# A decoder layer on eight cores: first loads cut in halves, and the memory mean by VectorE adds and one matmul

**Profiler page.** One profiled execution on the slowest core, in us unless ns is written; L12 is line 12 of the kernel. 1 busy time (PEld: TensorE's weight loads), 2 busy tenths in 40 slices (PEclk: granted clock), 3 DMA queues, 4 the chain that ended last, 5 costly groups with the idle time before them and its releaser, 6 DMA issues.

```text
span 468.4 us, 5415 instructions; the slowest of 8 cores (456.3 to 468.4 us)
## 1 busy us (share of the span) xinstructions
PE 433.3 (93%) x2112; PEld 354.6 (76%) x2112; DVE 305.6 (65%) x335; ACT 261.8 (56%) x300; POOL 0.2 (0%) x4
## 2 busy tenths in 40 slices
PE   1999999999999999999999799998895999997994
PEld 0888788778777878897887577787674888877883
DVE  2992335477734544896834966988646599888692
ACT  4952484435553555553635559758455687667661
POOL 0000000000000000000000000000000000000000
PEclk9999999999999999999999799999998999998998
DMA  7960147241100032134317469698938799999931
GB/s 201 314 198 0 43 137 225 85 141 52 45 1 0 1 114 74 46 106 146 127 45 228 141 203 317 181 352 275 327 86 323 243 326 326 344 339 339 350 156 45
DMA packets 18488, 82.01 MB, mean 175 GB/s; under 512 B 2432, under 2 KB 2688, under 8 KB 14112
## 3 DMA queue, kind: packets, MB, share of 16 engines
q1 hardware_dynamic: 18464, 81.68, 53.4%
HBM read 80.68 MB, written 0.52 MB: 173 GB/s over the span
## 4 chain that ended last, share of the span: by engine, by line
PE 68%; DMA 11%; DVE 11%; ACT 5%; issue 3%; DVEq 0%; SPq 0%; ACTq 0%
PE ps L615 19%; PE ps L597 12%; PE ps L865 9%; PE ps L731 7%; DMA w_raw<-weights_in 7%; PE ps L908 7%; PE ps L646 5%; DMA w2a_raw<-weights_in 4%; PE ps L679 4%; DVE w_lo L1198 3%; PE ps L664 2%; ACT w_hi L951 2%; PE ps L687 2%; DVE e L1294 1%; DVE wx_lo L1198 1%
## 5 line engine op out<-in xcount | busy, mean ns | idle before, releaser
L1198 DVE TENSOR_TENSOR w_lo<-w_raw,w_hi 128x1024 fp32r<-128x1024 f32 x61 | 72.8, 1222 | 47.4 <-ACT w_hi L951 47.0
L951 ACT ACTIVATE w_hi<-w_raw 128x1024 fp32r<-128x1024 f32 x61 | 62.1, 1050 | 15.4 <-DMA w_raw<-weights_in 15.4
L1203 DVE TENSOR_TENSOR w2a<-w2a_raw,w2a 128x2048 fp32r<-128x2048 f32 x16 | 36.5, 2289 | 11.5 <-ACT w2a L956 11.5
L615 PE MATMUL ps<-w_hi,n_hi 128*128 128x512 f32 x112 | 36.7, 408 | 0.0
L615 PE MATMUL ps<-w_hi,n_lo 128*128 128x512 f32 x112 | 34.9, 392 | 0.0
L615 PE MATMUL ps<-w_lo,n_hi 128*128 128x512 f32 x112 | 34.8, 391 | 0.0
L956 ACT ACTIVATE w2a<-w2a_raw 128x2048 fp32r<-128x2048 f32 x16 | 30.4, 1916 | 7.5 <-DMA w2a_raw<-weights_in 7.5
L597 PE MATMUL ps<-n_hi,w_hi 128*128 128x512 f32 (+1 forms) x128 | 29.5, 372 | 0.0
L597 PE MATMUL ps<-n_hi,w_lo 128*128 128x512 f32 (+1 forms) x128 | 28.2, 362 | 0.0
L597 PE MATMUL ps<-n_lo,w_hi 128*128 128x512 f32 (+1 forms) x128 | 28.2, 362 | 0.0
L1291 DVE SCALAR_TENSOR_TENSOR e<-z,e 128x1024 f32<-128x1024 f32 x8 | 9.8, 1226 | 24.2 <-ACT e L1040 24.2
(11 more groups left out here) (228 smaller groups left out, 856.9 us busy)
## 6 DMA issues: line engine op xcount, KB each, us to landing
w_raw<-weights_in SPq DMA_DIRECT2D x61, 512.0 KB, 6.1
w2a_raw<-weights_in SPq DMA_DIRECT2D x16, 1024.0 KB, 15.0
w2c_raw<-weights_in SPq DMA_DIRECT2D x9, 1024.0 KB, 16.8
w2b_raw<-weights_in SPq DMA_DIRECT2D x8, 1024.0 KB, 16.5
wx_raw<-weights_in SPq DMA_DIRECT2D x11, 512.0 KB, 8.9
x_f<-x_t_in SPq DMA_DIRECT2D x8, 512.0 KB, 12.6
gain_r<-gain_rows_in SPq DMA_DIRECT2D x3, 512.0 KB, 9.1
mem_f<-mem_t_in SPq DMA_DIRECT2D x1, 1024.0 KB, 6.2
```

The lines of the kernel that those rows point to most:

```text
L615: ins = pe.matmul(to, a(j * per_unit + m), w[:, blk(m, HALF)], start=(j == 0 and n == 0 and m == 0), stop=(u == units[-1] and n == 2 and m ...
L951: act.activation(hi, raw, ACT.Copy).then_inc(w_rounded, 1)
L1198: dve.tensor_tensor(lo, raw, hi.bitcast(F32), ALU.subtract).then_inc(w_rest, 1)
L1203: dve.tensor_tensor(lo, raw, hi.bitcast(F32), ALU.subtract).then_inc(w2_rest, 1)
```

**Timings so far.**

- time, median of 3 runs: 472.99 us (470.85 to 478.8)
- the profiled execution, own time: 470.21 us
- its span on the slowest core: 468.4 us (cores 456.3 to 468.4)
- busy: PE, PEld, DVE, ACT: 93%, 76%, 65%, 56%
- DMA: 82.01 MB, mean 175 GB/s
- chain that ended last, by engine: PE 68%; DMA 11%; DVE 11%; ACT 5%; issue 3%

**Task.**

```python
h = x
n = _rmsnorm(h, g_mix[l])
proj = n @ w_in[l]                      # q_A k_A v_A q_B k_B v_B gate_A gate_B
o_a = dilated attention (8 heads, rotary);  o_b = stick-breaking attention (8 heads)
mixed = sigmoid(gate_a) * (o_a @ w_up_a[l]) + sigmoid(gate_b) * (o_b @ w_up_b[l])
h = h + mixed @ w_out[l]
h = h + _memory_attention(_rmsnorm(h, g_mem_q[l]), _rmsnorm(mem, g_mem_kv[l]),
                          w_q_mem[l], w_kv_mem[l], w_o_mem[l])
h = h + _swiglu(_rmsnorm(h, g_ffn[l]), w_ffn_gate[l], w_ffn_up[l], w_ffn_down[l])
return _rmsnorm(h, g_final)

def _rmsnorm(x, g):
    y = x * lax.rsqrt(jnp.mean(x * x, axis=-1, keepdims=True) + RMS_EPS)
    return y * g
```

**Patch.** At the start, x block 0 and weight unit 0 are each loaded and split in two halves of 512 columns, in the order w first half, x first half, x second half, x block 1, w second half. For block 0 TensorE goes through the first four banks with all three parts, then the last two; each half has semaphores of its own. The second half of weight unit 0, which only block 1 uses, is rounded behind block 1's own rounding. For the memory mean, VectorE adds the eight blocks of squares into one in three steps (1024, 512 and 256 columns), and TensorE multiplies the one block that is left. The diff, without the declarations of the semaphores:

```diff
@@ -549,7 +552,12 @@
                     for a, b in ((0, 8), (8, 0)):
                         sp.dma_start(to[head + a:head + a + 8, :], of[head + b:head + b + 8, :]).then_inc(swap_in[n % 2], 16)
 
-            for k in range(KT):
+            sp.dma_start(w_raw[:, 0, 0:HALF], weights[0][:, 0:HALF]).then_inc(first_w_in, 16)
+            sp.dma_start(x_f[:, 0, 0:HALF], x_t[0][:, 0:HALF]).then_inc(first_x_in, 16)
+            sp.dma_start(x_f[:, 0, HALF:T], x_t[0][:, HALF:T]).then_inc(x_in[0], 16)
+            sp.dma_start(x_f[:, 1, :], x_t[1]).then_inc(x_in[1], 16)
+            sp.dma_start(w_raw[:, 0, HALF:], weights[0][:, HALF:]).then_inc(w_in[0], 16)
+            for k in range(2, KT):
                 sp.dma_start(x_f[:, k, :], x_t[k]).then_inc(x_in[k], 16)
                 if k % 2 == 0:
                     load(k // 2)
@@ -718,10 +726,19 @@
                         block_means()
                     order = [(g, n) for g in range(VB_FIRST) for n in range(3)] if last else [
                         (g, n) for n in range(3) for g in range(VB_FIRST)]
-                    pe.wait_ge(w_rounded, u + 1)
+                    if k == 0:
+                        order = [(g, n) for some in (range(4), range(4, VB_FIRST)) for n in range(3) for g in some]
+                        pe.wait_ge(first_w_hi, 1)
+                    else:
+                        pe.wait_ge(w_rounded, u + 1)
                     for g, n in order:
                         a, w = parts[n]
-                        if g == 0:
+                        if k == 0:
+                            if g == 0:
+                                pe.wait_ge((first_x_hi, first_x_lo, first_w_lo)[n], 1)
+                            elif g == 4 and n < 2:
+                                pe.wait_ge((x_hi, x_lo)[n], 1)
+                        elif g == 0:
                             if n == 0:
                                 pe.wait_ge(x_hi, k + 1)
                             elif n == 1:
@@ -771,11 +788,9 @@
                 to = bank_of(g)
                 if name == "mmean":
 
-                    pe.wait_ge(mem_sq_s, 1)
+                    pe.wait_ge(mem_sum_s, 1)
                     open_bank(g)
-                    for k in range(KT):
-                        ins = pe.matmul(to[:, 0:NM], mean_w[:], mem_sq[:, k, :], start=(k == 0), stop=(k == KT - 1))
-                    ins.then_inc(group_full, 1)
+                    pe.matmul(to[:, 0:NM], mean_w[:], mem_sq[:, 0, :], start=True, stop=True).then_inc(group_full, 1)
                 elif name == "mk":
                     if g == G_MK[0]:
                         pe.wait_ge(mem_hi_s, 1)
@@ -957,15 +972,27 @@
 
             def split_x(k):
 
-                act.wait_ge(x_in[k], 16)
-                act.activation(n_hi[:, k, :], x_f[:, k, :], ACT.Copy, scale=gain[:, KT + k:KT + k + 1]).then_inc(x_hi, 1)
-                if k % 2 == 0:
+                g = gain[:, KT + k:KT + k + 1]
+                if k == 0:
+                    act.wait_ge(first_w_in, 16)
+                    act.activation(w_hi[:, 0, 0:HALF], w_raw[:, 0, 0:HALF], ACT.Copy).then_inc(first_w_hi, 1)
+                    act.wait_ge(const_in, 16)
+                    act.wait_ge(first_x_in, 16)
+                    act.activation(n_hi[:, 0, 0:HALF], x_f[:, 0, 0:HALF], ACT.Copy, scale=g).then_inc(first_x_hi, 1)
+                    act.wait_ge(x_in[0], 16)
+                    act.activation(n_hi[:, 0, HALF:T], x_f[:, 0, HALF:T], ACT.Copy, scale=g).then_inc(x_hi, 1)
+                else:
+                    act.wait_ge(x_in[k], 16)
+                    act.activation(n_hi[:, k, :], x_f[:, k, :], ACT.Copy, scale=g).then_inc(x_hi, 1)
+                if k == 1:
+                    act.wait_ge(w_in[0], 16)
+                    act.activation(w_hi[:, 0, HALF:], w_raw[:, 0, HALF:], ACT.Copy).then_inc(w_rounded, 1)
+                elif k and k % 2 == 0:
                     round_w(k // 2)
                 if k >= 2:
                     act.wait_ge(x_sum, k)
                 act.activation(sq[:, k % 2, :], x_f[:, k, :], ACT.Square).then_inc(x_sq, 1)
 
-            act.wait_ge(const_in, 16)
             for k in range(KT):
                 split_x(k)
             def mem_squares():
@@ -1202,12 +1229,29 @@
                 dve.wait_ge(w2_rounded, v + 1)
                 dve.tensor_tensor(lo, raw, hi.bitcast(F32), ALU.subtract).then_inc(w2_rest, 1)
 
+            def x_rest(k, at):
+                return dve.scalar_tensor_tensor(n_lo[:, k, at], x_f[:, k, at], gain[:, KT + k:KT + k + 1],
+                                                n_hi[:, k, at].bitcast(F32), ALU.mult, ALU.subtract)
+
+            def first_w_rest(at):
+                return dve.tensor_tensor(w_lo[:, 0, at], w_raw[:, 0, at], w_hi[:, 0, at].bitcast(F32), ALU.subtract)
+
             dve.wait_ge(const_in, 16)
             for k in range(KT):
+                if k == 0:
+                    dve.wait_ge(first_x_hi, 1)
+                    x_rest(0, slice(0, HALF)).then_inc(first_x_lo, 1)
+                    dve.wait_ge(first_w_hi, 1)
+                    first_w_rest(slice(0, HALF)).then_inc(first_w_lo, 1)
+                    dve.wait_ge(x_hi, 1)
+                    x_rest(0, slice(HALF, T)).then_inc(x_lo, 1)
+                    continue
                 dve.wait_ge(x_hi, k + 1)
-                dve.scalar_tensor_tensor(n_lo[:, k, :], x_f[:, k, :], gain[:, KT + k:KT + k + 1],
-                                         n_hi[:, k, :].bitcast(F32), ALU.mult, ALU.subtract).then_inc(x_lo, 1)
-                if k % 2 == 0:
+                x_rest(k, slice(0, T)).then_inc(x_lo, 1)
+                if k == 1:
+                    dve.wait_ge(w_rounded, 1)
+                    first_w_rest(slice(HALF, UNIT)).then_inc(w_rest, 1)
+                elif k % 2 == 0:
                     rest(k // 2)
                 if k:
                     dve.wait_ge(x_sq, k + 1)
@@ -1339,6 +1383,12 @@
                 dve.wait_ge(group_full, g + 1)
                 dve.wait_ge(x_r, 1)
                 dve.tensor_tensor(to, src, r, ALU.mult).then_inc(frees(g), 1)
+
+            def mem_sums():
+                dve.wait_ge(mem_sq_s, 1)
+                step(dve.tensor_tensor(mem_sq[:, 0:4, :], mem_sq[:, 0:4, :], mem_sq[:, 4:8, :], ALU.add))
+                step(dve.tensor_tensor(mem_sq[:, 0:2, :], mem_sq[:, 0:2, :], mem_sq[:, 2:4, :], ALU.add))
+                dve.tensor_tensor(mem_sq[:, 0, :], mem_sq[:, 0, :], mem_sq[:, 1, :], ALU.add).then_inc(mem_sum_s, 1)
 
             def mem_normalised():
                 dve.wait_ge(mem_r_s, 1)
@@ -1437,6 +1487,8 @@
                 i = WEIGHTS_IN.get(s)
                 if i is not None and i >= HEADS:
                     inverse(i)
+                if s == G_KA[3][1]:
+                    mem_sums()
                 if s == G_GATE[2]:
                     mem_normalised()
                 for u in SPLITS.get(s, ()):
```

More of the change, by code:

```diff
@@ L413, in build @@
         x_in = [sem(f"x{k}_in") for k in range(KT)]
+        first_w_in, first_x_in, first_w_hi, first_x_hi, first_w_lo, first_x_lo = (
+            sem("first_w_in"), sem("first_x_in"), sem("first_w_hi"), sem("first_x_hi"), sem("first_w_lo"), sem("first_x_lo"))
         own_in, row_in = sem("own_in"), [sem(f"row{n}_in") for n in range(3)]
@@ L421, in build @@
         consts_set = sem("consts_set")
+        mem_sum_s = sem("mem_sum_s")
         mem_sq_s, mem_r_s, mem_n_s, mem_hi_s, mem_lo_s = (
```

**Predicted.** The prediction took the chain of waits to run through TensorE or what TensorE waits for, at the start and the memory mean: 2.8 + 3.2 - 0.5 = 5.5 us off about 472.5 us gives 467 us, range 463.4 to 470.8.

**After the run.** The kernel now needs 0.82% less time.

The changed kernel is faster by 0.8%: the ratio of its time to that of the kernel before is 0.9918, 95% interval 0.9894 to 0.9943, which is 3.9 us (2.7 to 5.0) of 473 us. Put on the 472.99 us of before, that is 469.1 us. The profiled execution took 465.4 us with a span of 463.3 us on its slowest core.

A forecast was written before the change was run, and what follows sets the result against it.

The forecast's parts named there:

- 3.2 us off TensorE: At the memory mean: of TensorE's 3.72 us on 16 matmul records, two remain, about 0.45 us, so 3.2 us go.
- 2.3 us of adds for VectorE: Ahead of the memory mean: three VectorE adds, 1.23 us for the first, about 2.3 us in all, fit into idle time.
- 0.4 us of delay for the weight rest: Behind the adds at the memory mean: the weight rest moves by about 0.4 us, its unit being wanted only later.
- the weight transfer in the chain: Behind the memory mean: released by TensorE's use of an older unit, so it moves too; no separate size given.
- the forecast's strongest counter-argument: Earlier requests lengthen contended weight transfers, adds hold back weight rests: both gains go, 2 us added, 475 us.
- The 0.5 us taken off for waits that do not move: Whole kernel: 0.5 us subtracted from the gains for waits on transfers or on VectorE that do not move.
- the term of 2.8 us: At the start: first matmul needs 512 KB instead of 1 MB, estimated 2.8 us earlier, moving the whole block sweep.
- the landing of one transfer of 512 KB: At the start: the 512 KB the first matmul needs with halves was taken to have landed near 6.9 us.
- the forecast's 7.6 us: At the start: first matmul at about 7.6 us, from landing near 6.9 us plus one half rounding, about 0.6 us.
- Behind the first matmul the forecast held: In the block sweep: second block wanted at about 13.5 us, after the second weight half should be rounded.

**Why the forecast was right in direction and half of it too large.**

**The outcome and its cause.** The change took 0.8% off (ratio 0.9918, 0.9894 to 0.9943; 3.9 us). Nearly all of it is the memory mean: with that part alone the cores ended 3.1 us earlier on average (457.6 against 460.8 us, error 0.3, ratio 0.993), and with the halved start alone 0.4 us earlier (460.3 us, error 0.4, ratio 0.999); together 3.5 us. The forecast was 467 us, a gain of 1.2%; the ratio on the 472.99 us of before gives 469.1 us, inside the forecast range, with two thirds of the forecast gain.

**Right: the memory mean.** The forecast took 3.2 us off TensorE, 2.3 us of adds for VectorE in time that it had idle, and 0.4 us of delay for the weight rest behind them. Measured: TensorE came 3.0 us sooner to the work behind (0.54 us instead of 3.55 us, alike on all eight cores), the adds took 1.21 + 0.69 + 0.42 = 2.32 us and ended at 238.6 us, before TensorE got there at 239.04 us, and the weight rest began 0.42 us later (238.53 against 238.11 us), 0.2 us of which is that this core as a whole was later there; TensorE did not wait for it. It also said that the weight transfer in the chain would move along, since TensorE's use of an older unit releases it: it started 2.85 us earlier, and it was not longer, as the forecast's strongest counter-argument had it, but shorter (5.92 against 6.75 us). The 0.5 us taken off for waits that do not move was not needed: 3.1 us (error 0.3) arrived at the end.

**Wrong: the start.** The step that failed is the term of 2.8 us: with halves the first matmul, which began at 10.50 us, was to begin at about 7.6 us, since half the bytes would have landed at 6.9 us and half a rounding would follow. On the average of eight cores and of two traces each, the first matmul began at 8.73 us with halves (9.16 and 8.29) and at 9.48 us without (9.64 and 9.32): 0.75 us earlier, not 2.8. Two errors make up the difference of about 2.1 us:

- About 1.0 us was the base. 10.50 us was the latest of the eight cores of one execution; the mean over both traces is 9.48 us. The start of a core is not a fixed number but a draw: with the same halves it ran from 6.9 to 11.5 us.
- About 1.1 us was the landing, which the transfers queued behind delay. The forecast took the landing of one transfer of 512 KB for that of two transfers of 256 KB. The one transfer landed at 6.67 and 6.50 us on average in the two traces with the old start, the second of the two halves at 8.18 and 7.29 us, in both traces 2.2 us behind the first half. By then 1031 and 1000 kB had been moved on average, of which the two halves are 524 kB. With the later transfers issued only after that landing, it came at 6.14 and 7.12 us, 1.1 and 1.6 us behind the first half, and the first matmul began at 7.63 us on average (7.14 and 8.12). That this is the forecast's 7.6 us is in part luck: the landing was 0.3 us earlier than forecast, and from there to the first matmul it took 1.0 us instead of 0.7. Landings of the same transfers differ by 0.9 and 1.0 us between two traces, so the 1.1 us is a rough size; the shorter gap between the two halves is the steadier sign of the cause.

Behind the first matmul the forecast held. In the sweep over the eight blocks of x, TensorE's first stage, TensorE waited for nothing more with halves on any core, and its first 126 matmuls took 30.84 us against 30.57 us on the slowest cores. The last bank of the sweep began at 45.53 and 44.65 us on average in the two traces with halves, against 45.74 and 45.84 us without: 0.7 us earlier, of which the time shows 0.4 us, with an error as large. The latest core began at 11.5 and 11.0 us with halves, and at 10.5 and 9.8 us without; that this cost time is not shown, as in the changed kernel the core that began last ended at 461.6 us and the slowest at 463.3 us.

**Open.** What holding the later transfers back until the first two halves have landed is worth in time is not settled. Of the 1.1 us that it brings at the first matmul 0.4 us are left at the end of the sweep, whose last bank then began at 44.3 and 45.1 us, because TensorE now waits within the sweep on five and on six of the eight cores. The halved start with this wait took 0.9949 (0.9914 to 0.9983) of the time of the kernel before, and its cores ended 1.9 us earlier (error 0.5), against 0.4 us (error 0.4) without the wait; but these two ran on different chips, the trace with the wait was only 0.6 us ahead of the kernel before at the end of the sweep, and by the later core of each pair of neighbouring cores, which is nearer to the metric, the gains are 1.4 us (error 0.5) and 0.5 us (error 0.7).

With whole units and the old mean, the same hold moved the landing of the first megabyte only to 7.99 us from 8.43 and 8.11 us, although 1448 and 1423 kB instead of 1057 kB had been moved by then. So the halves suffer from what is queued behind them and whole units hardly do; whether the reason is their 2 KB rows, their number in the queue or something else was not tried. Nor was the core's own queue told apart from the loads of the other seven cores, which the wait holds back as well. Loading both units whole, w first, started TensorE at 9.38 us, 0.2 and 1.1 us behind the two traces with halves; that 512 KB less bought so little without the hold is shown, why is not. Each landing rests on eight cores of one execution.

**What to carry to other kernels.**

Cutting a first load in half brings its first half sooner only if the queue then lets it finish: look at how many bytes had been moved when the piece landed, and if it is far more than the piece, try a wait in the issuing queue before the next transfer. Then see how much of it is left further on: here 1.1 us became 0.4 us. Price a start from all cores of a trace, not from the slowest one, which holds that execution's bad luck. Sums of many blocks by a constant matrix on TensorE are worth moving to VectorE where TensorE is the chain and VectorE has idle time just before: here 3.0 us of TensorE for 2.3 us of adds, kept to the end.

**What the runs showed of the hardware that was not expected.**

Pieces of 256 KB at the head of the queue landed little sooner than pieces of 512 KB: the second transfer at 8.18 and 7.29 us (2 x 256 KB), at 8.43, 8.11 and 8.39 us (2 x 512 KB), all issued at 1.6 us. The same transfer of the same kernel landed between 6.8 and 10.5 us on the eight cores of one execution. Holding the third transfer back until the second has landed did not lengthen the kernel (465.59 us, one execution), although the second block of x then landed 1 us later (11.53 against 10.53 us with the whole change) and TensorE then waited during the sweep on five of eight cores.
